# Moving clips, exponentials, copies and one transpose within the two mixers of a fused two-layer block

## The diff under test

In the first layer, the two clips of the first scan steps go from VectorE to ScalarE (as a Relu, after the last attention exponentials). ScalarE's copies for step 1 go ahead of two of the four squares, and the transpose and high part of tile 7 go later: TensorE transposes tile 7 behind its first output group. On GpSimd `skip(s)` goes ahead of the reciprocal root. In the second layer, the four clips for batch 1 go from (j, n) = (1, 10), (2, 15), (3, 9), (3, 11) to (1, 2), (1, 6), (2, 2), (2, 14), the exponentials from (2, 2), (3, 6), (3, 13), (3, 15) to (1, 15), (2, 2), (2, 15), (3, 6), and one GpSimd subtraction from j = 3 to j = 2. The selection of batch 1's factors goes from the second head pair of batch 1 to the last pair of batch 0 and the start of batch 1.

```diff
 # first layer, ScalarE
                 exponentials(b_next, TILES[1:])
+            for s in range(SSM_GROUPS):
+                act.wait_ge(steps_ok, s + 1)
+                nc.scalar.activation(steps_in[:, s], steps_in[:, s], ACT.Relu).then_inc(first_clipped, 1)
             act.wait_ge(mix_in, 16)
...
             copies(0)
-            for e in range(4, 8):
+            for e in range(4, 7):
                 high(e)
             decay(1)
-            for t in range(TT):
+            att_square(0)
+            high(7)
+            att_square(1)
+            copies(1)
+            for t in range(2, TT):
                 att_square(t)
-            copies(1)
             rest_of_scan()
 # first layer, VectorE
-            for s in range(SSM_GROUPS):
-                dve.wait_ge(steps_ok, s + 1)
-                nc.vector.tensor_scalar(steps_in[:, s], steps_in[:, s], 0.0, None, ALU.max).then_inc(first_clipped, 1)
             for e in range(2):
                 low(e)
 # first layer, TensorE
-            for e in range(4, 8):
+            for e in range(4, 7):
                 turn_m(e)
             group(0, (0,))
+            turn_m(7)
             steps_ahead(1)
 # first layer, GpSimd
-            nc.gpsimd.memset(half_neg[:], -0.5).then_inc(pool_step, 1)
             for s in range(STEPS):
+                skip(s)
                 if s == 1:
                     pool.wait_ge(sum_ok, TT)
+                    nc.gpsimd.memset(half_neg[:], -0.5).then_inc(pool_step, 1)
                     rsqrt(att_f[:], att_f[:], ALPHA ** 2 / D_MODEL, ALPHA ** 2 * EPS1)
-                skip(s)
                 if s + G < STEPS:
                     scan_steps(s + G)
 # second layer, the places of the pieces
-        CLIPS_AT = [(1, 10), (2, 15), (3, 9), (3, 11)]
-        EXPS_AT = [(2, 2), (3, 6), (3, 13), (3, 15)]
+        CLIPS_AT = [(1, 2), (1, 6), (2, 2), (2, 14)]
+        EXPS_AT = [(1, 15), (2, 2), (2, 15)]
 # second layer, ScalarE, in fill(n)
                             if n in SLOTS:
                                 evacuate(i, j + 1, *part_at(j + 1, n))
+                            if i == 0 and (j, n) in EXPS_AT:
+                                exps(1, EXPS_AT.index((j, n)))
...
+                        elif i == 0 and n == 6:
+                            exps(1, 3)
...
-                        if i == 0 and (j, n) in EXPS_AT:
-                            exps(1, EXPS_AT.index((j, n)))
 # second layer, GpSimd
-                    if i == 0 and j in (1, 3):
-                        log_decay_steps(1, 2 + j // 2)
+                    if i == 0 and j in (1, 2):
+                        log_decay_steps(1, j + 1)
 # second layer, VectorE
             def heads_of(i):
-                if i == 0:
-                    select_decays(0)
+                select_decays(i)
...
-                    if i and j == 1:
-                        select(1)
-                        select_decays(1)
                     decayed(i, j)
 # second layer, VectorE, in fill(n)
                             if n in SLOTS:
                                 doubled(i, j + 1, *part_at(j + 1, n))
+                            if i == 0 and (j, n) in CLIPS_AT:
+                                clip(1, CLIPS_AT.index((j, n)))
                         elif n in (3, 4, 6, 8):
...
+                        elif i == 0 and n == 5:
+                            select(1)
...
-                        if i == 0 and (j, n) in CLIPS_AT:
-                            clip(1, CLIPS_AT.index((j, n)))
```

## The program it belongs to

```python
def reference(x, ...):
    x = first_block(x, ...)    # projection; dilated attention (16 heads); SSD scan (16 heads, 2 groups); w_out; layer norm
    return second_block(x, ...)  # modulated rms norm; gated delta net (16 heads, chunks of 128); w_out; gate; rms norm

# the decays that the change touches, first and second layer
decay = jnp.exp(segsum(adt))                                                         # first
decay = jnp.exp(jnp.where(lower, gc[..., :, None] - gc[..., None, :], -jnp.inf))     # second
```

## Where the time went without the edit

| what | value |
|---|---|
| median of 3 runs | 1058.24 us (1057.06 to 1059.29) |
| profiled execution, its time | 1057.06 us |
| its span in the trace | 1054.9 us |
| TensorE (PE) busy | 1021.7 us, 97% of the span |
| VectorE (DVE) busy | 656.6 us, 62% |
| ScalarE (ACT) busy | 434.1 us, 41% |
| GpSimd (POOL) busy | 220.7 us, 21% |

### Its profile

How to read it: one execution, slowest core, us unless ns; L and a number is a source line. 1 busy time by engine, 2 the same in 40 slices (tenths; PEclk the granted TensorE clock), 3 DMA queues, 4 the chain that set the end, 5 groups by cost and what they waited for, 6 DMA issues and landing times. The chain is left out here.

```text
span 1054.9 us, 14031 instructions
## 1 busy us (share of the span) xinstructions
PE 1021.7 (97%) x5374; PEld 830.3 (79%) x5374; DVE 656.6 (62%) x1079; ACT 434.1 (41%) x866; POOL 220.7 (21%) x168
## 2 busy tenths in 40 slices
PE   8999999999999999999899999999999998989997
PEld 5888888888766677788678788888888877878886
DVE  4244656621247778757746657785696777976726
ACT  4223234332458853332524343356423547224432
POOL 0010000000001352104000001100106853046792
PEclk9999999999999999999999999999999999999999
DMA  9277642233323343231424437435322132213402
GB/s 314 80 252 246 225 135 100 81 119 125 116 69 92 106 162 94 92 134 41 170 80 141 153 136 268 140 120 180 138 102 81 61 102 79 80 28 114 180 2 80
DMA packets 60818, 132.35 MB, mean 125 GB/s; under 512 B 6096, under 2 KB 6480, under 8 KB 60624
## 3 DMA queue, kind: packets, MB, share of 16 engines
q1 hardware_dynamic: 58304, 118.67, 33.3%
q0 software_dynamic: 2304, 12.58, 3.3%
q10 hardware_dynamic: 144, 0.20, 0.1%
HBM read 117.22 MB, written 14.22 MB: 125 GB/s over the span
## 5 line engine op out<-in xcount | busy, mean ns | idle before, releaser
L285 DVE TENSOR_TENSOR w_lo<-raw,w_hi 128x2048 fp32r<-128x2048 f32 x57 | 134.2, 2355 | 214.5 <-ACT w_hi L281 198.4
L281 ACT ACTIVATE w_hi<-raw 128x2048 fp32r<-128x2048 f32 x51 | 97.4, 1911 | 200.4 <-PE projections_ps L126 156.9
L124 PE MATMUL projections_ps<-projections_x_hi,w_hi 128*128 128x512 f32 x208 | 81.1, 390 | 0.4 <-ACTq L641 0.4
L126 PE MATMUL projections_ps<-projections_x_hi,w_lo 128*128 128x512 f32 x208 | 80.9, 389 | 0.0
L125 PE MATMUL projections_ps<-projections_x_lo,w_hi 128*128 128x512 f32 x208 | 80.9, 389 | 0.0
L124 PE MATMUL projections_ps<-w_hi,projections_x_hi 128*128 128x512 f32 x192 | 74.9, 390 | 0.0
L126 PE MATMUL projections_ps<-w_hi,projections_x_lo 128*128 128x512 f32 x192 | 74.7, 389 | 0.0
L125 PE MATMUL projections_ps<-w_lo,projections_x_hi 128*128 128x512 f32 x192 | 74.7, 389 | 0.0
L242 DVE SCALAR_TENSOR_TENSOR resid<-resid,mixer_cw 128x512 f32<-128x512 f32 x96 | 64.9, 746 | 0.0
L742 POOL TENSOR_TENSOR tok<-tok,attention_recip 128x512 f32<-128x512 f32 x8 | 8.3, 1042 | 229.9 <-DVE attention_recip L830 229.9
L124 PE MATMUL mixer_ps<-w_hi,mixer_ha_hi 128*128 128x512 f32 (+1 forms) x132 | 53.1, 402 | 1.8 <-ACT tok L2470 0.9
(11 more groups left out here) (359 smaller groups left out, 2467.9 us busy)
## 6 DMA issues: line engine op xcount, KB each, us to landing
raw<-in_w_in SPq DMA_DIRECT2D x26, 1024.0 KB, 5.0
raw<-in_gdn_w_in SPq DMA_DIRECT2D x24, 1024.0 KB, 5.0
tok<-in_ada_w POOLq DMA_DIRECT2D x16, 768.0 KB, 6.2
raw<-in_w_out SPq DMA_DIRECT2D x8, 1024.0 KB, 5.1
qkv_kept<-mixer_ring SPq DMA_DIRECT2D x8, 1024.0 KB, 4.2
mixer_st<-qkv_kept SPq DMA_DIRECT2D x32, 256.0 KB, 2.9
raw<-in_gdn_w_out SPq DMA_DIRECT2D x8, 1024.0 KB, 5.4
resid<-in_att_bias SPq DMA_DIRECT2D x16, 256.0 KB, 2.7
```

The lines of the kernel that those rows point to most:

```text
L124: nc.tensor.matmul(out, w_hi, x_hi, start=first, stop=False, skip_group_check=True)
L126: return nc.tensor.matmul(out, w_lo, x_hi, start=False, stop=last, skip_group_check=True)
L281: self.nc.scalar.activation(self.hi[s][:], self.raw[s][:], ACT.Copy).then_inc(self.hi_ready, 1)
L285: engine.tensor_tensor(self.lo[s][:], self.raw[s][:], self.hi[s][:], ALU.subtract)\
```

## A guess before measuring

TensorE, busy for 97% of the span, was taken as the bound, so only short PE waits could change. The terms, 1.6 - 1.0 - 1.5 + 1.0 = 0.1 us, gave 1058.3 us, range 1055.9 to 1060.6 us.

## Timing with the edit

The kernel now needs 1.2% more time.

The kernel after the change takes 1071.33 us (median; 1071.28 to 1071.86), the kernel before in the same measurement 1058.76 us: a ratio of 1.0119 (95% interval 1.0102 to 1.0138), 12.6 us slower. One plain warning is needed to read the profile after: its own execution took 1063.69 us at a mean granted clock of 0.995, the timed ones 1071.3 to 1071.9 us at 0.986 to 0.988. Its trace shows the new waits, and not the whole loss.

A forecast was written before the change was run, and what follows sets the result against it.

The forecast's parts named there:

- the price of a clip: Second layer: four clips ahead of an eviction on the same chain, charged about 0.25 us each, 1.0 us lost.
- strongest case against itself: Second layer: each new clip wholly on the chunk chain, nearly 1.2 us, about 3.8 us more, 1062.1 us; chance of slower 0.18.
- a gain of 0.5 us: Second layer's clips: 1.5 us given back by old waits, less 1.0 us charged for the new places.
- The waits said to go: Second layer: TensorE's 0.95 us behind the last head pair's clip and 0.51 us in pair 1, 1.5 us gained.
- the earlier selection: Second layer: selecting factors early gives nothing, as TensorE's products ended the wait behind it.
- 1.6 us lost at the end of attention: First layer: two ScalarE Relus, 2.1 us in all, delay high parts, low parts and copies; 1.6 us lost.
- 1.0 us gained between the first scan steps: First layer, steps 0 to 1: copies ahead of two squares remove TensorE's 1.03 us wait for VectorE's residual; 1.0 us gained.

## Review

### Why the prediction was wrong

The prediction was 1058.3 us with a range of 1055.9 to 1060.6 us, no measurable change; the kernel took 1071.33 us for 1058.76 us, 1.0119 times as long (1.0102 to 1.0138).

**The main cause.** Three of the four clips that the change moved in the second layer (VectorE's maximum that clips the decay differences) were put where GpSimd has an instruction under way; two of them lost much by it. The clip then makes no headway until that instruction has ended: these two took 2.26 and 3.73 us in place of 1.22 us and ended 1.08 and 1.09 us after GpSimd. TensorE, which needs the eviction behind the clip, waited 1.81 and 2.72 us, and in nearly all executions, by their mean clock, its granted clock also fell. With the second layer's part alone the kernel took 1069.62 us for 1059.51 us, and its trace shows 17 us at half clock right behind the wait of 1.81 us, a cost of 6.9 us by comparison with the trace that kept the clock. With the whole change but these two clips at other places, and the fourth one place on, it took 1061.68 us for 1059.18 us: some 10 us of the 12.6 us were gone.

**The step that failed: the price of a clip.** The prediction charged 0.25 us for each clip in its new place, 1.0 us for four, and in its strongest case against itself nearly 1.2 us each, the clip's whole length. The waits of TensorE that are new behind the four clips measured 0.57, 1.81, 2.72 and 0 us, 5.1 us in sum. With the two old waits of 1.5 us that went and 0.8 us behind the selection, the stretch lost 4.4 us by the rows where the forecast had a gain of 0.5 us. Both prices take an instruction's duration as its own. It depends on the other engine: with all clips kept in place and one GpSimd subtraction of 1.9 us moved away, the second clip took 1.22 us, and TensorE's wait fell from 1.81 to 0.77 us. So the place on the chain alone costs 0.77 us here, three times the charge, and the meeting with GpSimd the rest. That kernel still took 1067.97 us for 1059.22 us, since the third clip then waited longer. In every case where a clip was issued during one of these GpSimd instructions, which work on whole tiles, it ended when that instruction had ended and about 1.1 us of its own were added. The selection of batch 1's factors, a VectorE instruction that the change also moved, ended right behind GpSimd:

| kernel, clip | GpSimd ends at, us | clip issued, us | clip ends, us | after GpSimd, us |
|---|---|---|---|---|
| whole change, first | 825.68 | 825.19 | 826.76 | 1.08 |
| whole change, second | 832.44 | 831.26 | 833.52 | 1.08 |
| whole change, third | 847.25 | 844.61 | 848.34 | 1.09 |
| second layer's part alone, third | 853.57 | 851.61 | 854.65 | 1.08 |
| GpSimd's 4.5 us instruction cut into four, third | 853.32 | 852.98 | 854.41 | 1.09 |
| GpSimd's subtraction moved, third | 847.99 | 844.55 | 849.06 | 1.07 |
| whole change, selection (0.19 us long) | 868.54 | 867.10 | 868.58 | 0.04 |

The clips were issued between 0.34 and 3.44 us before GpSimd's end, and what was left of them then is the same to 0.02 us. If the two engines shared a bandwidth, a clip that had overlapped longer would have had less left to do; no trace shows that. It holds the other way round too: GpSimd's product of 128x1024 behind the third clip took 3.33 us where it took 2.36 us behind no clip, and a GpSimd instruction on 128x8 elements, issued during the first clip, took 1.15 us for 0.20 us and ended 0.06 us after the clip.

The Trainium skill, page "SBUF — State Buffer", section "Who interferes with whom", says of this that a VectorE instruction with two inputs in SBUF and a GpSimd instruction that reads SBUF contend for a shared pair of ports, and that the later one stops entirely until the earlier has ended. For the clips, which have two inputs in SBUF, the trace agrees, in the last column; the eviction behind the third clip, which reads PSUM, took its 0.41 us beside a GpSimd instruction of 3.33 us. It doesn't agree for every GpSimd instruction: in the trace before the change VectorE's `output_E` product, with two inputs in SBUF, took its usual 1.23 us though a GpSimd power on 128x4 elements of 1.04 us was under way. The selection has one input tensor, and no run here shows why it waited.

The collision could have been read before the change. In the first layer of the kernel before, a VectorE multiplication with two inputs in SBUF (`tok<-output_y,tok`) that takes 0.69 us elsewhere took 1.42 us beside GpSimd's subtraction, the last two of these rows; the first two are the power and the `output_E` product:

```profile
377.93 1.04 POOL L1439 TENSOR_TENSOR att_f<-att_f,output_half_neg 128x4 f32<-128x4 f32 x1
...
378.56 1.23 DVE L1518 TENSOR_TENSOR output_E<-output_E,output_cb 128x1024 f32<-128x1024 f32 x1
...
380.65 1.89 POOL L1445 TENSOR_TENSOR steps_in<-steps_in,logs 128x1024 f32<-128x1024 f32 x1
...
381.68 1.42 DVE L1551 TENSOR_TENSOR tok<-output_y,tok 128x512 f32<-128x512 f32 x1
```

**What it left out: the clock.** The prediction had no term for it. The timed runs of the whole change show a mean granted clock of 0.986 to 0.988, the kernel before in the experiments 0.990 to 0.997. Which execution loses it isn't settled by the rows: the profiled execution of the whole change had the same waits of 1.81 and 2.72 us, kept the clock there, and took 1063.69 us. The timed executions of the whole change have no trace; that they lost the clock at the second clip is inferred from their mean clock and from two traces of kernels with the second clip in the same place beside the same GpSimd instruction (the second layer's part alone, and the whole change with the 4.5 us GpSimd instruction cut into four), both of which fall there. With the second clip alone at another place, the fall of 17 us was gone and the kernel took 1065.28 us for 1059.22 us.

**The waits said to go** did go: the 0.95 us behind a clip of 1.21 us in the last head pair and the 0.51 us behind the clip in pair 1 are not in the trace after, 1.5 us as forecast. But the earlier selection, said to give nothing and charged nothing, met GpSimd: it took 1.48 us for 0.19 us, and TensorE's wait for a low part rose from 0.23 to 1.05 us.

**The first layer** was forecast at 1.6 us lost at the end of attention and 1.0 us gained between the first scan steps, 0.6 us in sum. The first layer's part alone took 1060.83 us for 1059.51 us, 1.001 times as long (0.9999 to 1.002), 1.3 us. The loss had the right mechanism: two Relus, 2.00 us together, put the low parts 1.95 us later, and TensorE began its first transposes for the scan 1.2 us late (367.78 us against 366.57 us). The gain didn't come: the wait of 1.03 us stayed at 0.87 us, since the residual then waited 2.39 us for a reciprocal root that the same change had put behind another GpSimd instruction. The prediction read the copies as the only thing that this wait hung on. The first layer's sum thus missed by less than a microsecond, and with a gain of 1.0 us in it that did not come; the second layer made the result.

### What to carry to other kernels

Before an instruction of VectorE that reads two tensors in SBUF is moved to another place, look at GpSimd's row of the timeline there, not only at VectorE's: if a long instruction on whole tiles is under way, add the rest of it to the price. When TensorE is near 100% busy, price a new wait of one or two microseconds not only by its length but also by the granted clock behind it, which here cost more than the waits, and look at the clock of every timed run, since the profiled one may have kept it.

### What the runs showed of the hardware

With the second layer's part alone, the granted clock fell to half within 0.4 us of the end of a wait of 1.81 us, though TensorE had been busy for 7.59 of the 10 us up to there, and it stayed at half for 17 us in which TensorE was never idle. In two other kernels (the whole change with the second clip elsewhere, and with GpSimd's subtraction moved) it fell near the end of waits of 2.73 and 3.50 us, and came back after 3.4 us. The same wait of 1.81 us left the clock alone in one traced execution of three, that of the whole change. A wait of 3.1 to 3.2 us in batch 1, which the kernel before and the changed ones have, left the clock alone in the traces of the kernel before and of the whole change; with the second layer's part alone the clock fell in it, for 6.8 us, and with two clips at other places 1.5 us behind it, for 3.4 us. A wait of a given length is thus a risk to the clock in these traces, and not a certain loss.
